# First layer: three projection slabs in steps among the attention's units, and one convolution chunk on GpSimd

### What does this kernel compute?

```python
def first_block(x, ...):
        u = rms_norm(h, mix_norm_g[l])
        proj = u @ w_in[l]
        q, k, v, glu_a, glu_g = jnp.split(proj, splits, axis=-1)
        attn_out = moba_attention(heads(q), heads(k), heads(v), rel_bias)
        conv_out = conformer_conv(glu_a, glu_g, conv_w[l], conv_b[l], conv_ln_g[l], conv_ln_b[l])
        mixed = jnp.concatenate([attn_out, conv_out], axis=-1)
        h = h + mixed @ w_out[l]
        u = rms_norm(h, ffn_norm_g[l])
        h = h + (jax.nn.silu(u @ w_gate[l]) * (u @ w_up[l])) @ w_down[l]

def conformer_conv(a, g, w_dw, b_dw, ln_g, ln_b):
    u = a * jax.nn.sigmoid(g)
    u = lax.conv_general_dilated(u, w_dw[:, None, :], ...) + b_dw    # 512 channels, 31 taps, causal
    mu = jnp.mean(uf, axis=-1, keepdims=True)
    var = jnp.mean(jnp.square(uf - mu), axis=-1, keepdims=True)
    un = (uf - mu) * lax.rsqrt(var + LN_EPS) * ln_g + ln_b
    return jax.nn.silu(un)
```

### What does the change do?

The first layer's projection runs seven of its ten slabs ahead of the attention; the order of slabs is now one of queries, one of keys, one of values, and then the second of each. The last three run in 24 steps (six matmuls, or twelve of half the width, each) among the first eight iterations of the attention loop, in score banks 2 and 3; until unit 9 all scores share banks 0 and 1. ScalarE moves such a slab out of the banks, and ScalarE and VectorE split the weights of the slab two further on, in the iteration in which it ends. The convolution's fourth chunk is done by GpSimd, each tap a multiplication into a scratch tile and an addition; VectorE has three chunks left, two taps behind each unit, and now also in the three iterations ahead of unit 0, where the third layer's attention does its top-k rounds as well.

```diff
 FILLED = {i: steps[-1][0] for i, steps in STEPS.items() if steps[-1][1] == 7}
-TOKENS = (5, 6, 9, 12)
+TOKENS = {"in1": (6, 9), "in2": (5, 6, 9, 12)}
+STEPS1 = {-3: [(7, 0), (7, 1), (7, 2)], -2: [(7, 3), (7, 4), (7, 5)], -1: [(7, 6), (7, 7)],
+          0: [(8, 0), (8, 1), (8, 2)], 1: [(8, 3), (8, 4), (8, 5)], 2: [(8, 6), (8, 7)],
+          3: [(9, 0), (9, 1), (9, 2), (9, 3)], 4: [(9, 4), (9, 5), (9, 6), (9, 7)]}
+FILLED1 = {i: steps[-1][0] for i, steps in STEPS1.items() if steps[-1][1] == 7}
+ALONE1 = 9
 ALONE = 16 + 24 + AHEAD
 LATER = {26: 0, 27: 1, 28: 2, 30: 3}
...
             return ps[:, 2 * pair + lane, 0:u.w]

+        def shared(u):
+
+            return u.n < {1: ALONE1, 2: ALONE, 3: 0}[u.t]
+
         def evicted(run, i):

-            late = run[0].t == 2
-            k = 19 if late and i == 24 else -1 if late and i == 21 else i - 2
-            u = run[k] if 0 <= k < len(run) else None
-            return u if u is not None and u.last and u.kind != "diff" else None
+            hold = 24 if run[0].t == 2 else 0
+            return [u for k, u in enumerate(run) if u.last and u.kind != "diff" and max(k + 2, hold) == i]

         def lanes_of(u):
...
                 pool.dma_start(bias_t[:, h, :], mirrored).then_inc(sem["bias_out"], 16)
+            wait("glu", 4)
+            nc.gpsimd.tensor_scalar(cacc[:, 3, :], cu[:, 3, 0:S], col("conv_w", 3 * TAPS), col("conv_b", 3),
+                                    ALU.mult, ALU.add).then_inc(sem["taps3"], 1)
+            for j in range(1, TAPS):
+                if j > 2:
+                    wait("taps3", 2 * (j - 2) + 1)
+                nc.gpsimd.tensor_scalar(tmp[:, 1 + j % 2, :], cu[:, 3, j:j + S], col("conv_w", 3 * TAPS + j), None, ALU.mult
+                                        ).then_inc(sem["taps3"], 1)
+                wait("taps3", 2 * j)
+                nc.gpsimd.tensor_tensor(cacc[:, 3, :], cacc[:, 3, :], tmp[:, 1 + j % 2, :], ALU.add
...
                 q = slice(u.qt * P, (u.qt + 1) * P)
-                if u.t == 2 and 1 <= u.n < ALONE:
+                if u.n >= 1 and shared(u):
                     wait("taken", 2 * u.n)
                 elif u.n >= 2:
                     wait("taken", 2 * (u.n - 1))
@@ -523,6 +541,8 @@
                     wait("rope", 5 + u.p)
                 if u.kind == "fox" and u.first and u.p % 2 == 0:
                     wait("qkv", QKV["in2"] + (9 if u.p == 0 else 12))
+                if u.t == 1 and u.n in (0, 8, ALONE1):
+                    wait("qkv", {0: 3, 8: 5, ALONE1: 6}[u.n])
                 if u.t == 2 and u.n == ALONE:
                     wait("qkv", QKV["in2"] + 13)
...
                     wait("oev", u.group - 1)
+                if u.t == 1 and u.m == 8:
+                    wait("qkv", 6)
...

-            def filler(j, step):
-
-                n = BASE["in2"] + j
+            def filler(name, j, step):
+
+                n = BASE[name] + j
                 if step == 0:
                     wait("wlo", n + 1)
-                    wait("qkv", QKV["in2"] + j)
-                if j not in TOKENS:
...
                     for j, step in steps.get(i, ()):
-                        filler(j, step)
+                        filler(f"in{run[0].t}", j, step)
...
             pe.matmul(ps[:, BT, :], ones, tmp[:, 3, :], start=True, stop=True).then_inc(sem["sums"], 1)
-            for j in range(10):
-                project("in1", j, in_fill("norm0") if j == 0 else None, tokens=j >= 8)
+            for j in range(7):
+                project("in1", j, in_fill("norm0") if j == 0 else None, tokens=j >= 6)
                 if j == 0:
                     pe.wait_ge(sem["bias_in"], 32)
                     pe.matmul(ps[0:HEADS, 6, :], bb[:, :], oh[:, 0:512], start=True, stop=True)
                     pe.matmul(ps[0:HEADS, 7, 0:P], bb[:, :], oh[:, 512:640], start=True,
                               stop=True).then_inc(sem["brow_mm"], 1)
-            wait("qkv", 6)
-            attend(runs_of(1)[0])
-
-            wait("taps", 4 * TAPS)
+            attend(UNITS[1], STEPS1)
+
+            wait("taps", 3 * TAPS)
             for c in range(4):
+                if c == 3:
+                    wait("taps3", 2 * TAPS - 1)
                 pe.matmul(ps[:, BT, :], ones, cacc[:, c, :], start=c == 0, stop=c == 3
                           ).then_inc(sem["ln_sum"], 1)
...

+            def move_first(j, pair):
+
+                wait("slab", BASE["in1"] + j + 1)
+                bank = ps[:, 2 * pair:2 * pair + 2, :]
+                if j in TOKENS["in1"]:
+                    c = 0 if j == 6 else 256
+                    A.copy(v1[:, :, c:c + 256], bank.rearrange("p b (t c) -> p (b t) c", c=256)
+                           ).then_inc(sem["qkv"], 1)
+                else:
+                    c = {4: 0, 5: 4, 7: 2, 8: 6}[j]
+                    A.activation(qk1[:, c:c + 2, :], bank, ACT.Copy, scale=SCALE if c < 4 else 1.0
+                                 ).then_inc(sem["qkv"], 1)
...
                         move(run[i])
+                    if i in filled and run[0].t == 1:
+                        move_first(filled[i], 1)
                     if i in filled:
-                        split(BASE["in2"] + filled[i] + 2)
-                    u = evicted(run, i)
-                    if u is not None:
-                        if u.kind == "fox" and u.p == 0:
-                            wait("slab", BASE["in2"] + 13)
+                        split(BASE[f"in{run[0].t}"] + filled[i] + 2)
+                    for u in evicted(run, i):
+                        if u.p == 0 and u.kind in ("moba", "fox"):
+                            wait("slab", BASE["out1"] if u.t == 1 else BASE["out2"])
...
-                        A.activation(qk1[:, 2 * (j - 4):2 * (j - 4) + 2, :], bank, ACT.Copy,
-                                     scale=SCALE if j < 6 else 1.0).then_inc(sem["qkv"], 1)
-                    else:
-                        A.copy(v1[:, :, 256 * (j - 8):256 * (j - 7)], bank.rearrange(
-                            "p b (t c) -> p (b t) c", c=256)).then_inc(sem["qkv"], 1)
+                    move_first(j, o % 2)
             act.preload_act_table_set("natural_log_exp_and_others")
-            attend(runs_of(1)[0])
+            attend(UNITS[1], FILLED1)
             for c in range(4):
                 wait("ln_dve", c + 1)
                 A.activation(tmp[:, c, :], cacc[:, c, :], ACT.Square).then_inc(sem["ln_act"], 1)
@@ -1285,7 +1315,7 @@
                     h_low(i, f, 1)

             tap_order, latest = [], {}
-            for lo, hi, n in ((0, 1, 9), (0, 2, 9), (0, 3, 9), (0, 4, 4 * TAPS - 27)):
+            for lo, hi, n in ((0, 1, 9), (0, 2, 9), (0, 3, 3 * TAPS - 18)):
                 for _ in range(n):
                     done = [sum(c == d for d, _ in tap_order) for c in range(4)]
...
                 for _ in range(count):
                     k = done_taps[0]
...

-                if j in TOKENS:
+                if j in TOKENS["in2"]:
                     move_tokens("in2", j, v2, {6: 768, 9: 0, 12: 256}[j], pair=1)
                 else:
                     c = {7: 0, 8: 4, 10: 2, 11: 6}[j]
                     move_features("in2", j, qk2[:, c:c + 2, :], SCALE if c < 4 else 1.0, pair=1)
                 split(BASE["in2"] + j + 2)

-            def attend(run, spare=lambda: None, filled={}):
+            def attend(run, spare=lambda i: None, filled={}):
                 n, kind = len(run), run[0].kind
                 ends = {i: u for i, u in enumerate(run) if u.last}
                 name = f"att{run[0].t}"
@@ -1420,24 +1450,25 @@
                             sb_left(run[a - 1])
                         else:
                             factors(run[a - 1])
-                    if 0 <= i < n:
-                        spare()
-                    if i in filled:
+                    if i in filled and run[0].t == 2:
                         filled_slab(filled[i])
-                    u = evicted(run, i)
-                    if u is not None:
+                    elif i in filled:
+                        split(BASE["in1"] + filled[i] + 2)
+                    for u in evicted(run, i):
                         fills[name] += 1
                         c = (4 if u.kind == "sb" else 0) + u.p
                         wait("ahi", FILL[name] + fills[name])
                         Vv.tensor_tensor(a_lo[:, c, :], ps[:, BO + u.group % 2, :],
                                          a_hi[:, c, :].bitcast(F32), ALU.subtract).then_inc(sem["oev"], 1)
+                    if i < n:
+                        spare(i)
                     if i - 5 in ends and ends[i - 5].kind == "diff":
                         u = ends[i - 5]
                         wait("df_root", u.p + 1)
                         Vv.scalar_tensor_tensor(out=qk2[:, 8 + u.p, :], in0=ps[:, BO + u.group % 2, :],
                                                 scalar=small[:, 6:7], in1=tmp[:, 0, :], op0=ALU.mult,
```

(48 more changed lines are left out.)

### Where does the old version spend its time?

The page is one execution under the profiler, slowest core; times in us unless marked ns, Lnnn a source line. Parts: engine busy times, 40 slices in busy tenths (PEclk is TensorE's granted clock), DMA queues, the critical chain, the costliest instruction groups (busy, mean ns, idle before and its releaser), DMA issues.

```text
span 1919.9 us, 23479 instructions
## 1 busy us (share of the span) xinstructions
PE 1833.1 (95%) x8886; PEld 1465.9 (76%) x8886; DVE 1105.2 (58%) x1664; ACT 754.6 (39%) x1089; POOL 114.7 (6%) x114
## 2 busy tenths in 40 slices
PE   5987999999999989989999999999978999999998
PEld 4874788888887777768888888877755788888886
DVE  5889444444333665554676763347998266766422
ACT  4225443333223224453544542222257354445321
POOL 0000010000021100531000000100000100000000
PEclk9997999999999999989999999999989999999999
DMA  4430032323232411112222232332110122232321
GB/s 157 151 108 3 25 107 87 109 87 102 95 110 91 151 66 45 48 42 69 107 94 103 87 109 90 108 121 88 66 45 1 45 94 104 87 109 87 108 89 66
DMA packets 25719, 166.24 MB, mean 87 GB/s; under 512 B 3082, under 2 KB 3210, under 8 KB 6704
## 3 DMA queue, kind: packets, MB, share of 16 engines
q1 hardware_dynamic: 23328, 158.83, 24.1%
q0 software_dynamic: 1744, 5.37, 0.9%
q10 hardware_dynamic: 576, 1.05, 0.1%
HBM read 163.10 MB, written 2.13 MB: 86 GB/s over the span
## 4 chain that ended last, share of the span: by engine, by line
PE 88%; DVE 6%; issue 2%; ACT 2%; DMA 0%; DVEq 0%; SPq 0%; ACTq 0%
PE ps L394 25%; PE ps L396 25%; PE ps L395 25%; PE ps L554 1%; DVE cacc L1309 1%; PE ps L535 1%; PE ps L577 1%; PE ps L409 1%; PE ps L408 1%; PE ps L407 1%; DVE ring L1363 1%; ACT ring L936 1%; ACT w_hi L789 1%; PE ps L613 1%; DVE tmp L1372 1%
## 5 line engine op out<-in xcount | busy, mean ns | idle before, releaser
L394 PE MATMUL ps<-a_hi,w_hi 128*128 128x512 f32 x1616 | 636.6, 394 | 8.2 <-DVE a_lo L1138 3.8
L396 PE MATMUL ps<-a_hi,w_lo 128*128 128x512 f32 x1616 | 629.7, 390 | 0.0
L395 PE MATMUL ps<-a_lo,w_hi 128*128 128x512 f32 x1616 | 629.4, 389 | 0.0
L394 PEld LDWEIGHTS ps<-a_hi,w_hi 128*128 128x128 f32 x1616 | 303.7, 188 | 84.0 <-issue 17.4
L395 PEld LDWEIGHTS ps<-a_lo,w_hi 128*128 128x128 f32 x1616 | 303.7, 188 | 65.1 <-issue 2.6
L396 PEld LDWEIGHTS ps<-a_hi,w_lo 128*128 128x128 f32 x1616 | 303.6, 188 | 63.7
L1132 DVE TENSOR_TENSOR w_lo<-raw,w_hi 128x2048 fp32r<-128x2048 f32 x82 | 192.4, 2346 | 247.6 <-ACT w_hi L789 247.6
L789 ACT CAST w_hi<-raw 128x2048 fp32r<-128x2048 f32 x82 | 156.0, 1902 | 350.5 <-PE ps L396 298.2
L394 PE MATMUL ps<-h_hi,w_hi 128*128 128x512 f32 x528 | 206.2, 391 | 0.0
L396 PE MATMUL ps<-h_hi,w_lo 128*128 128x512 f32 x528 | 205.4, 389 | 0.0
L395 PE MATMUL ps<-h_lo,w_hi 128*128 128x512 f32 x528 | 205.4, 389 | 0.0
(11 more groups left out here) (214 smaller groups left out, 2009.8 us busy)
## 6 DMA issues: line engine op xcount, KB each, us to landing
raw<-weights_dram SPq DMA_DIRECT2D x148, 1024.0 KB, 4.8
bias_t<-bias_rows_scratch POOLq DMA_DIRECT2D x8, 256.0 KB, 7.1
ncb<-decay_rows_scratch POOLq DMA_DIRECT2D x8, 256.0 KB, 5.0
out_dram<-xT SPq DMA_DIRECT2D x8, 256.0 KB, 2.0
xT<-x_in_dram ACTq DMA_DIRECT2D x4, 256.0 KB, 6.1
xT<-x_in_dram SPq DMA_DIRECT2D x4, 256.0 KB, 8.7
vec<-vectors_dram SPq DMA_DIRECT2D x1, 282.5 KB, 3.6
ring<-ramp_dram POOLq DMA_DIRECT2D x1, 260.0 KB, 5.4
```

The source lines that it names most:

```text
L394: pe.matmul(dst, wh, hi[:, k0 + k, :], start=start and k == 0, stop=False)
L395: pe.matmul(dst, wh, lo[:, k0 + k, :], start=False, stop=False)
L396: last = pe.matmul(dst, wl, hi[:, k0 + k, :], start=False, stop=stop and k == nk - 1)
```

### How long did it take before?

| what | value |
| --- | --- |
| time, median of 3 | 1922.59 us |
| profiled execution: time, span | 1921.71 us, 1919.9 us |
| busy over the span: PE, DVE, ACT, POOL | 1833.1, 1105.2, 754.6, 114.7 us |
| 100 to 110 us (slabs): PE, DVE busy of 10 us, granted clock | 10.00, 8.04, 1.00 |
| 150 to 160 us (attention): the same | 8.28, 9.93, 0.66 |
| 180 to 190 us (attention): the same | 7.77, 9.93, 0.66 |
| 200 to 210 us (end of it): the same | 10.00, 3.17, 1.00 |
| slab matmuls on the chain that ended last | one every 0.227 us, so 10.9 us a slab of 48 |
| three taps in a row on that chain | 1.99 us |
| 140 to 203 us: taps (L1309), value matmuls (L577) | 44, 30.3 us busy; 160, 14.8 us busy |

### Faster or slower?

The edit cost 0.56% of the run time.

The changed kernel takes 1933.0 us (median of five runs, 1931.51 to 1934.34) against 1922.59: 1.0056 of the time before, with a 95% interval of 1.0045 to 1.0067. It is slower by 10.4 us; 1918.3 us was forecast, and the time lies above the range. The profiled execution has a span of 1932.5 us, 12.6 us more than before.

What follows compares the result with a forecast made beforehand. VectorE was taken to set the pace before the first output projection: slab nine ends near 155 us, the stretch at 195 against 202.2. Less 3 us and 1 us, about 4 us are left: 1918.3 us, 8 in 10 between 1910 and 1927.

Steps and rivals of the forecast that it cites:

- GpSimd would slow VectorE: Ahead of the first output projection: GpSimd's multiplications and additions slow VectorE's taps in return, taken as 3 us.
- Filling TensorE's gaps with three slabs and taking 31 taps off VectorE: Before the first output projection: three slabs, 32.7 us of TensorE work, fill gaps; stretch ends at 195 us against 202.2.
- A group of four units with eight taps: First layer's attention, behind slab nine: two such groups at 12.3 us each, eight taps of 0.67 us instead of twelve.
- From the end of the last slab to the layer norm's sums: Move and splits 6 us, two groups at 12.3, taps, factors and exponentials 3, tail 6: 39.6 us.
- The strongest way to a slower kernel: GpSimd over 2.1 us an operation ends its chunk behind the attention, layer norm waits: 1930 us; slower overall 0.19.
- the forecast of 170 to 185: End of GpSimd's fourth convolution chunk: about 170 us, or 185 if VectorE slows it, just off the path.
- 1 us for the third attention: Third layer's attention: 1 us taken for top-k rounds that move ahead of it.

### Why was the prediction wrong?

The main cause: GpSimd's 60 multiplications and additions slowed VectorE's convolution taps (a tap is one shifted multiply-add over 128 channels), and VectorE was the engine that set the pace. Ten taps took 11.3 us beside GpSimd and 6.7 without. With the same program on all other engines and these 60 operations left out, the kernel took 1916.6 us, 0.9971 of the time before; with them 1933.0, 1.0056. They cost about 16 us.

- That GpSimd would slow VectorE was foreseen, at 3 us, for which the prediction gives no working. This is the term that failed: it measured about 16 us, or 17.6 us at the start of the layer norm's sums, the first step behind the attention (214.7 us against 197.1 without the 60 operations). GpSimd starts at 71.6 us, while the slabs of weights are still running. There VectorE had 1.9 us to spare per slab, and beside GpSimd it needs 13.5 to 14.3 us for a slab's ten taps and the split of its weights, against TensorE's 10.9. It comes to the attention late, and TensorE waits 13.3 us in one stretch for the first scores to be taken. The same operations on GpSimd, added to the old kernel with nobody using their result, made it 29 us slower (1951.0).
- Filling TensorE's gaps with three slabs and taking 31 taps off VectorE was to save by itself 7.6 us (the terms add up to 194.6 us at the layer norm's sums, against 202.2). This was right in kind and nearly in size: without the 60 operations 5.3 us were saved, and the sums began at 197.1 us.
- In part that is luck. A group of four units with eight taps was forecast at 12.3 us, from 15.0 less four taps. It took 14.4 us (186.1 to 200.5), and 14.7 without the 60 operations. VectorE's own work there was 12.4 us, as reckoned, but it stood idle for 2.0 us, because the chain runs over ScalarE's exponentials and TensorE's transposes and values as well. With the chunk on GpSimd and no slab steps, where such a group had no tap left, it still took 10.1 us, and that at a granted clock of 1.00; the group of 14.4 us had 0.81 on average. The estimate took VectorE's sum for the period of a loop over three engines. From the end of the last slab to the layer norm's sums the forecast had 39.6 us, and about 40 were measured without the 60 operations, so other terms were too large by as much as the groups were too small.
- The strongest way to a slower kernel was named as GpSimd ending behind the attention, at 1930 us. The time came near that, but not on this way: at 2.10 and 1.53 us an operation GpSimd ended at 183.5 us, within the forecast of 170 to 185 and 31 us ahead of its reader. GpSimd made the kernel slower without ever being waited for.
- Smaller slips: less the 3 us and 1 us for the third attention, the prediction's own terms leave 3.6 us and not the 4.3 that its 1918.3 us stands for; and of the 1 us almost nothing showed, with 12.5 of the 12.6 us lost ahead of the layer norm.
- Neither half pays alone. With the slab steps and all taps on VectorE the kernel took 1928.5 us, 1.0042 of the time before: all taps stayed with VectorE, and it stood idle 17.1 us for the slabs' ends, 9.1 before. With the chunk on GpSimd and no steps it took 1936.9, 1.0076. Taking a chunk off VectorE for nothing would have been worth 11.9 us to the stepped kernel (1928.5 against 1916.6); moving it to GpSimd cost more than it freed.

How the two engines meet is shown by what was run beside what. 100 memsets on GpSimd, which write SBUF and read nothing, left the taps at 747 ns and the time at 1.0004 of before. So it is not any work of GpSimd, nor its writing to SBUF, that slows a tap. The Trainium skill, "SBUF — State Buffer", section "Who interferes with whom", says that a VectorE instruction with two SBUF inputs contends with a GpSimd instruction that reads SBUF, not with one that only writes it. The traces agree: a tap took 1166 ns on average beside GpSimd's multiplications and additions, 745 once they were done and 747 beside memsets, and there was no change for the row minimum that takes one operand from PSUM (484 against 485 ns). That the reading alone does it was not run by itself. VectorE slows GpSimd as well, as the timelines of GpSimd (60 to 90 us) and of VectorE (60 to 135 us) in the changed kernel show:

```profile
72.56 4.12 POOL L340 TENSOR_SCALAR tmp<-cu,vec 128x512 f32<-128x512 f32 x1
...
78.25 2.00 POOL L340 TENSOR_SCALAR tmp<-cu,vec 128x512 f32<-128x512 f32 x1
...
87.38 2.93 POOL L343 TENSOR_TENSOR cacc<-cacc,tmp 128x512 f32<-128x512 f32 x1
```

```profile
73.03 2.28 DVE L1162 TENSOR_TENSOR w_lo<-raw,w_hi 128x2048 fp32r<-128x2048 f32 x1
...
86.88 2.28 DVE L1162 TENSOR_TENSOR w_lo<-raw,w_hi 128x2048 fp32r<-128x2048 f32 x1
```

The multiplication that met a weight split of 2.28 us took 4.12 us, 2.1 us more than the next one; the addition that met the next split took 2.93 us, 1.4 us more than the mean of all 30.

### What carries over to other kernels?

Work moved to GpSimd was not free for VectorE here, where both read tensors in SBUF: price it by what it adds to every VectorE operation whose tensors all lie in SBUF during its whole run, from its first instruction on, and not only by when it ends. Where VectorE sets the pace, as it did here, filling TensorE's gaps gains nothing until VectorE has less to do. When a loop passes over three engines, don't take the busy time of one for its period once that one has been relieved.

### What did the runs show of the hardware that was not expected?

Beside a chain of 180 memsets on GpSimd (0.47 us each, 84.5 us in all), one VectorE tensor_scalar with its only tensor operand in SBUF, 0.54 us by itself, stood from 71.00 to 155.19 us: it was held up not for the length of one memset but until the chain was about to end, at 155.66 us, and the kernel took 1991.0 us. A chain of 100 such memsets cost taps of two SBUF operands nothing (747 ns, as in the kernel before). And a GpSimd multiplication of 128x512, which took 0.98 us in its first instance (the one that adds the bias too), took 2.10 us on average in the 30 that followed, most of them beside VectorE's taps.
